# Mixing stage: splits moved into the neighbouring stages, branch weights asked for earlier, first output products moved to its end

**Profiler page.** The page is one execution under the profiler, slowest core; times in us unless marked ns, Lnnn a source line. Parts: engine busy times, 40 slices in busy tenths (PEclk is TensorE's granted clock), DMA queues, the critical chain, the costliest instruction groups (busy, mean ns, idle before and its releaser), DMA issues. The chain is left out here.

```text
span 1931.7 us, 24170 instructions
## 1 busy us (share of the span) xinstructions
PE 1775.5 (92%) x8818; PEld 1362.4 (71%) x8818; DVE 1426.3 (74%) x2014; ACT 907.3 (47%) x1143; POOL 227.1 (12%) x165
## 2 busy tenths in 40 slices
PE   7999999989999999999998879939999999999980
PEld 7768877767777777777776657736777777777760
DVE  5678666678788886677626665568999999999966
ACT  5533111133334444334435440017777777877752
POOL 1100000030000030000001320001122212211103
PEclk9999999999999999999998989959999999999995
DMA  4111121112443321312205641077999999999937
GB/s 191 66 44 50 41 86 64 46 46 69 149 140 123 110 65 47 135 61 93 69 30 201 234 173 44 33 293 285 391 397 400 398 399 397 403 395 396 405 134 280
DMA packets 75644, 356.64 MB, mean 185 GB/s; under 512 B 8521, under 2 KB 11081, under 8 KB 49193
## 3 DMA queue, kind: packets, MB, share of 16 engines
q1 hardware_dynamic: 66088, 321.97, 44.6%
q0 software_dynamic: 5888, 20.97, 3.4%
q10 hardware_dynamic: 3584, 12.58, 1.6%
HBM read 299.53 MB, written 55.97 MB: 184 GB/s over the span
## 5 line engine op out<-in xcount | busy, mean ns | idle before, releaser
L2206 DVE TENSOR_TENSOR wa_lo<-wa,w_hi 128x2048 fp32r<-128x2048 f32 x128 | 289.8, 2286 | 15.5 <-ACT w_hi L2119 14.1
L2119 ACT ACTIVATE w_hi<-wa 128x2048 fp32r<-128x2048 f32 x128 | 244.6, 1915 | 63.1 <-PE psum L2064 36.4
L1363 PE MATMUL psum<-h_hi,w_hi 128*128 128x512 f32 x512 | 226.0, 441 | 2.5 <-ACT gate_out L1174 1.6
L1363 PE MATMUL psum<-h_hi,w_lo 128*128 128x512 f32 x512 | 204.5, 399 | 0.0
L1363 PE MATMUL psum<-h_lo,w_hi 128*128 128x512 f32 x512 | 203.2, 397 | 0.0
L167 DVE MAX8 top<-sel 128x8 f32<-128x384 f32 (+5 forms) x192 | 171.2, 892 | 3.5
L2213 DVE TENSOR_TENSOR wb_lo<-wd,w_hi 128x2048 fp32r<-128x2048 f32 x64 | 143.9, 2289 | 34.6 <-ACT w_hi L2128 34.6
L2048 PE MATMUL psum<-w_hi,xT_hi 128*96 128x512 f32 x512 | 164.6, 402 | 5.1 <-DVE wa_lo L2206 5.1
L165 DVE MATCH_REPLACE8 sel<-top,sel 128x384 f32<-128x384 f32 (+5 forms) x192 | 168.2, 876 | 0.0
L2048 PE MATMUL psum<-wa_lo,xT_hi 128*96 128x512 f32 x512 | 161.2, 396 | 0.0
L2048 PE MATMUL psum<-w_hi,xT_lo 128*96 128x512 f32 x512 | 160.8, 395 | 0.0
(11 more groups left out here) (361 smaller groups left out, 3465.3 us busy)
## 6 DMA issues: line engine op xcount, KB each, us to landing
wa<-expert_up SPq DMA_DIRECT2D x128, 1024.0 KB, 10.2
wd<-expert_down SPq DMA_DIRECT2D x64, 1024.0 KB, 10.4
w<-w_gate SPq DMA_DIRECT2D x32, 512.0 KB, 4.1
gate_pre<-gate_out SPq DMA_DIRECT2D x64, 256.0 KB, 3.9
gate<-gate_pre SPq DMA_DIRECT2D x32, 512.0 KB, 4.8
ys<-yo ACTq DMA_DIRECT2D x32, 384.0 KB, 6.9
w<-w_T SPq DMA_DIRECT2D x18, 512.0 KB, 3.7
ys<-zeros SPq DMA_DIRECT2D x7, 1152.0 KB, 5.9
```

The lines of the kernel that those rows point to most:

```text
L1363: ins = nc.tensor.matmul(psum[:, 7, :], w[:, k, :], x[:, k, half * 512:(half + 1) * 512], start=(n == 0), stop=(n == BURST - 1))
L2119: nc.scalar.activation(hi_a(j, q).rearrange("p c m n -> p (c m n)"), wa[j][q][:, :, :, :].rearrange("p c m n -> p (c m n)"), ACT.Copy).the ...
L2206: nc.vector.tensor_tensor(wa_lo[j][q][:, :, :, :].rearrange("p c m n -> p (c m n)"), wa[j][q][:, :, :, :].rearrange("p c m n -> p (c m n)" ...
```

**Old kernel.**

| what | us |
|---|---|
| median of 3 runs (1931.39 to 1932.65) | 1932.52 |
| the profiled execution's own time | 1933.49 |
| its span in the profile | 1931.7 |
| TensorE busy (92%) | 1775.5 |
| VectorE busy (74%) | 1426.3 |
| ScalarE busy (47%) | 907.3 |
| first product of `mix` starts, us from the span's start | 1028.4 |
| last product of `mix` starts | 1128.0 |
| first product with w_out starts | 1139.7 |

**Task.**

```python
branches = jnp.stack([y_a, y_b, y_c, y_d], axis=2)             # each (b, s, 256)
up = jnp.einsum('bsnw,nwd->bsnd', branches, w_branch)
gates = jax.nn.sigmoid(jnp.einsum('bsd,de->bse', h, w_gate)).reshape(b, s, N_BRANCH, d)
mixed = jnp.sum(gates * up, axis=2)
x = x + jnp.einsum('bsd,de->bse', mixed, w_out)
h2 = rmsnorm(x, norm_ffn_g)
return x + hier_moe(h2, rgw, rgb, rew, reb, w1, w3, w2)
```

**Patch.** The high and low parts of the branch weights of d = 0 are made at the end of `attend`. The y are split in 16 pieces of 512 columns, where there were 8 of 1024, and each group of products of d = 0 waits for its own piece. Branch weights of d + 1 are asked for at the first gate load of tile d, once the products of tile d - 1 are done, where it was the third gate load. The eight pieces of w_out are split inside `mix`: on ScalarE behind the last sigmoid, on VectorE between and behind the last four gate multiplications. Behind the last branch product, TensorE makes the products of token tile 0 with w_out for the first seven of eight row tiles; `route` makes the eighth. In the diff, `s.w_out_hi`, `s.w_high` and the like are the former tiles and semaphores of `route`, made in `mix` now.

```diff
+        s.wb_lo = [sb(f"wb_lo{i}", [P, 4, 2, P], 192 + 4 * i, F32R) for i in range(2)]
+        s.wb_hi = [sb(f"wb_hi{i}", [P, 4, 2, P], (200, 172)[i], F32R) for i in range(2)]
...
+                if u == NU - 2:
+                    act.wait_ge(mix_in, 64)
+                    nc.scalar.activation(s.wb_hi[0][:, :, :, :], s.wb[0][:, :, :, :], ACT.Copy).then_inc(wb_split, 1)
...
+                if u == NU:
+                    dve.wait_ge(wb_split, 1)
+                    nc.vector.tensor_tensor(s.wb_lo[0][:, :, :, :], s.wb[0][:, :, :, :],
+                                            s.wb_hi[0][:, :, :, :].bitcast(F32), ALU.subtract)
...
+    def out_part(t, h, k):
+        toks, cols = slice(t * P, (t + 1) * P), slice(h * 512, (h + 1) * 512)
+        for i, (x, w) in enumerate(((mix_hi, s.w_out_hi), (mix_hi, s.w_out_lo), (mix_lo, s.w_out_hi))):
+            ins = nc.tensor.matmul(psum[:, 2 * (t % 2) + h, :], x[:, k, toks], w[:, k, cols],
+                                   start=(k == 0 and i == 0), stop=(k == KC - 1 and i == 2))
+        return ins
+    s.out_part = out_part
+    pieces = [(n, k, h) for n in order for h in range(2) for k in range(2)]
...
-                if c % 4 == 2 and c // 4 + 1 < KC:
+                if c % 4 == 0 and c // 4 + 1 < KC:
                     d = c // 4 + 1
                     sp.wait_ge(up_ready, 4 * (d - 1))
                     sp.dma_start(wb[d % 2][:, :, :, :], a["w_branch"][d]).then_inc(wb_in[d % 2], 16)
                 if c in (8, 16):
                     h = c // 16
-                    sp.wait_ge(y_low, KC)
+                    sp.wait_ge(y_low, 4 * 4)
                     sp.dma_start(w_out[:, :, h * 512:(h + 1) * 512],
...
-                pe.wait_ge(wb_low, d + 1)
-                if d == 0:
-                    pe.wait_ge(y_low, 2 * m + 2)
+                if d:
+                    pe.wait_ge(wb_low, d)
                 if c >= 4:
                     pe.wait_ge(up_used, c - 3)
                 w_h, w_l = (w[d % 2][:, "ABCD".index(n), :, :] for w in (wb_hi, wb_lo))
                 for h in range(2):
                     cols = slice(h * 512, (h + 1) * 512)
                     for k in range(2):
+                        if d == 0:
+                            pe.wait_ge(y_low, pieces.index((n, k, h)) + 1)
                         for r, (w, x) in enumerate(((w_h, y_hi[n]), (w_h, y_lo[n]), (w_l, y_hi[n]))):
                             ins = nc.tensor.matmul(psum[:, 2 * (c % 4) + h, :], w[:, k, :], x[:, k, cols],
                                                    start=(k == 0 and r == 0), stop=(k == 1 and r == 2))
                 ins.then_inc(up_ready, 1)
+            pe.wait_ge(up_used, 4 * KC - 3)
+            for h in range(2):
+                for k in range(KC - 1):
+                    if h == 0:
+                        pe.wait_ge(mix_low, k + 1)
+                    if k % 2 == 0:
+                        pe.wait_ge(s.w_low, halves.index((h, k)) + 1)
+                    s.out_part(0, h, k)
...
+            def high_w(n):
+                h, k = halves[n]
+                act.wait_ge(s.w_out_in[h], 16)
+                cols = slice(h * 512, (h + 1) * 512)
+                nc.scalar.activation(s.w_out_hi[:, k:k + 2, cols], w_out[:, k:k + 2, cols], ACT.Copy
+                                     ).then_inc(s.w_high, 1)
+
+            for n, k, h in pieces:
+                cols = slice(h * 512, (h + 1) * 512)
+                nc.scalar.activation(y_hi[n][:, k, cols], raw[n][:, k, cols], ACT.Copy).then_inc(y_high, 1)
...
-            high_mix(KC - 1)
+            for n in range(KC):
+                act.wait_ge(up_ready, 4 * KC - 3 + min(n, 3))
+                high_w(n)
+                if n == 5:
+                    high_mix(KC - 1)
...
-            low_b(0)
-            for i, n in enumerate(order):
-                for k in range(2):
-                    dve.wait_ge(y_high, 2 * i + k + 1)
-                    nc.vector.tensor_tensor(y_lo[n][:, k, :], raw[n][:, k, :], y_hi[n][:, k, :].bitcast(F32),
-                                            ALU.subtract).then_inc(y_low, 1)
+            def low_w(n):
+                h, k = halves[n]
+                dve.wait_ge(s.w_high, n + 1)
+                cols = slice(h * 512, (h + 1) * 512)
+                nc.vector.tensor_tensor(s.w_out_lo[:, k:k + 2, cols], w_out[:, k:k + 2, cols],
+                                        s.w_out_hi[:, k:k + 2, cols].bitcast(F32), ALU.subtract).then_inc(s.w_low, 1)
+
+            for i, (n, k, h) in enumerate(pieces):
+                cols = slice(h * 512, (h + 1) * 512)
+                dve.wait_ge(y_high, i + 1)
+                nc.vector.tensor_tensor(y_lo[n][:, k, cols], raw[n][:, k, cols], y_hi[n][:, k, cols].bitcast(F32),
+                                        ALU.subtract).then_inc(y_low, 1)
             low_b(1)
...
+                if d == KC - 1 and m < 3:
+                    low_w(m)
+            for n in range(3, KC):
+                low_w(n)
+                if n == 5:
+                    low_mix(KC - 1)
...
-            for i, (h, k) in enumerate(halves):
-                dve.wait_ge(w_high, i + 1)
-                cols = slice(h * 512, (h + 1) * 512)
-                nc.vector.tensor_tensor(w_lo[:, k:k + 2, cols], w_out[:, k:k + 2, cols],
-                                        w_hi[:, k:k + 2, cols].bitcast(F32), ALU.subtract).then_inc(w_low, 1)
             dve.wait_ge(gain_in, 16)
...
-                    for k in range(KC):
-                        if t == 0 and k % 2 == 0:
-                            pe.wait_ge(w_low, halves.index((h, k)) + 1)
-                        toks, cols = slice(t * P, (t + 1) * P), slice(h * 512, (h + 1) * 512)
-                        for i, (x, w) in enumerate(((mix_hi[:, k, toks], w_hi), (mix_hi[:, k, toks], w_lo),
-                                                    (mix_lo[:, k, toks], w_hi))):
-                            ins = nc.tensor.matmul(psum[:, 2 * (t % 2) + h, :], x, w[:, k, cols],
-                                                   start=(k == 0 and i == 0), stop=(k == KC - 1 and i == 2))
+                    for k in range(KC) if t else (KC - 1,):
+                        ins = s.out_part(t, h, k)
                 ins.then_inc(out_ready, 1)
```

More of the change, by code:

```diff
@@ L987, in attend @@
     yT_stored, c_in, a_in = sem("yT_stored"), sem("c_in"), sem("a_in")
-    mix_in = sem("mix_in")
+    mix_in, wb_split = sem("mix_in"), sem("wb_split")
     NB = NT * NH
@@ L1436, in mix @@
     wb = s.wb
-    wb_lo = [sb(f"wb_lo{i}", [P, 4, 2, P], 192 + 4 * i, F32R) for i in range(2)]
-    wb_hi = [sb(f"wb_hi{i}", [P, 4, 2, P], (172, 200)[i], F32R) for i in range(2)]
+    wb_lo, wb_hi = s.wb_lo, s.wb_hi
     gate = [sb(f"gate{i}", [P, SEQ], 160 + 4 * i) for i in range(3)]
@@ L1443, in mix @@
     s.mix_hi = mix_hi = sb("mix_hi", [P, KC, SEQ], 128, F32R)
-    s.w_out = w_out = sb("w_out", [P, KC, DM], 64)
+    w_out = sb("w_out", [P, KC, DM], 64)
+    s.w_out_lo, s.w_out_hi = sb("w_out_lo", [P, KC, DM], 64, F32R), sb("w_out_hi", [P, KC, DM], 0, F32R)
+    s.w_high, s.w_low = sem("wo_high"), sem("wo_low")
+    s.halves = halves = [(h, k) for h in range(2) for k in range(0, KC, 2)]
     s.w_out_in = [sem(f"w_out_in{i}") for i in range(2)]
@@ L1509, in high_mix @@
                 nc.scalar.activation(mix_hi[:, d, :], mixT[:, d, :], ACT.Copy).then_inc(mix_high, 1)
-            high_b(0)
-            for n in order:
-                for k in range(2):
-                    nc.scalar.activation(y_hi[n][:, k, :], raw[n][:, k, :], ACT.Copy).then_inc(y_high, 1)
+            def high_w(n):
[7 more added lines that the diff above has]
+                nc.scalar.activation(y_hi[n][:, k, cols], raw[n][:, k, cols], ACT.Copy).then_inc(y_high, 1)
             high_b(1)
@@ L1522, in _ @@
                 nc.scalar.activation(gate[c % 3][:, :], gate[c % 3][:, :], ACT.Sigmoid).then_inc(sig_ready, 1)
-            high_mix(KC - 1)
+            for n in range(KC):
[3 more added lines that the diff above has]
+                    high_mix(KC - 1)
         @block.gpsimd
         def _(pool):
-            pool.wait_ge(y_low, KC)
+            pool.wait_ge(y_low, 4 * 4)
             for d in range(KC):
@@ L1538, in low_b @@
             def low_b(d):
-                dve.wait_ge(wb_high, d + 1)
+                dve.wait_ge(wb_high, d)
                 nc.vector.tensor_tensor(wb_lo[d % 2][:, :, :, :], wb[d % 2][:, :, :, :],
@@ L1573, in _ @@
                     nc.vector.tensor_tensor(prod[pc][:, :], prod[pc][:, :], prod[pa][:, :], ALU.add).then_inc(pair_two, 1)
-            low_mix(KC - 1)
+                if d == KC - 1 and m < 3:
[4 more added lines that the diff above has]
+                    low_mix(KC - 1)
 def route(nc, a, s):
@@ L1581, in route @@
     NBLK = NE + N_OV
[L1583 to L1587, removed]
     gain = sb("gain2", [P, DM], 160)
@@ L1671, in _ @@
         def _(act):
-            for h, k in halves:
-                act.wait_ge(s.w_out_in[h], 16)
```

(2 more changed lines are left out.)

**Forecast.** TensorE was taken to set the pace in the mixing stage. About 10 us gained (3 us head, about 7 us middle) less 4 us lost in the tail gave 6 us net: 1926.5 us, range 1920.5 to 1931.5.

**Effect.** Slower: a run takes 0.72% more time than it did.

The changed kernel takes 1945.83 us in the median of 6 runs (1942.77 to 1948.38), beside 1931.41 us for the kernel before (1929.77 to 1932.65): a ratio of 1.0072, 95% interval 1.0061 to 1.0082. It is 14.4 us slower. The profiled execution took 1945.7 us, its span is 1943.8 us.

The account below looks back on a forecast made before the run.

Parts of the forecast that it names:

- the tail: Behind the last branch's first VectorE product: later block end and late gain delay the first norm and TensorE; 4 us lost.
- The head: Before TensorE's first product in the mixing stage: moved weight and y splits take 3 us of its 8.4 us wait.
- The middle: Later waits for split branch weights: earlier request removes most of 7.8 us, with weight-load waits about 7 us in all.
- a little: Deduction from the about 7 us gain, for the two w_out loads now in front of a gate; no figure given.
- VectorE's stand in front of its first w_out split: From 1121.74 + 1.22 VectorE stops for that split, made by ScalarE after its last sigmoid at 1127.52 + 1.06.
- 13 further operations of about 1.15 us: VectorE's remaining work, putting the block's end near 23 us behind the last branch's first product, before 14.3 us.
- The way to the other side: Slower case: VectorE's stall grows, delayed gate loads eat the middle gain, late gain decides alone: 1937 us; slower had chance 0.08.

**Why the prediction was wrong.**

**What was forecast.** 1926.5 us, by 10 us gained up to VectorE's first gate multiplication of the last column tile, and 4 us lost behind it, in the tail. Measured: 2.5 us lost up to there and 11.9 us in the tail, together 14.4 us slower.

**The main cause is the tail.** With the w_out splits and the whole first output product put back into the next block, and all else as changed, the kernel took 1934.6 us, not 1945.8 us. The tail loses in two ways. VectorE works in order: the first split of w_out stands ahead of three gate multiplications and waits 6.6 us for ScalarE, whose own order puts all sigmoids first. Moving the splits behind these multiplications, and nothing else, gave 1939.3 us. And the next block asks for x (eight loads) and then the gain of the norm only when the mixing block has ended, which is now 31.1 us after the last tile's first gate multiplication, where it was 15.5 us. The gain lands 14.1 us after that end, and TensorE, which has the output product behind it by then, waits 7.3 us for the normed rows. Asking for the gain ahead of x, and nothing else, gave 1937.6 us. Each of these two edits was run alone, so it is not shown that their gains add. Before the change the same 14 us were hidden: 26.6 us went by there up to the first transposes, 24.2 us of them with TensorE busy.

**The head was forecast rightly.** TensorE's first wait was to fall by 3 us and fell from 8.4 to 5.1 us. At the last tile, 1.9 us of that are left: with the old request for branch weights and all else as changed, the last tile's first gate multiplication comes 96.1 us after the start of the mixing block, where it came 98.0 us after it.

**The middle failed: about 7 us were to come from the earlier request for branch weights.** The step that failed is that the waits for split branch weights would go once the weights land early. The weights did land early, but TensorE still waited 8.8 us (7.8 us before). The split stands in VectorE's order behind the second gate multiplication of a tile, and this one waited for its gate: VectorE's waits for gates rose from 11.3 to 20.6 us.

The forecast also took TensorE for the engine that sets the pace in the mixing block. Two stretches, from the first gate multiplication to the last tile's first, before and after, show VectorE in that place (length of the stretch, then the busy time of TensorE, its weight loads, VectorE, ScalarE and GpSimd, the granted clock, the share of the transfer engines and GB/s):

```profile
1036.17:1121.74 85.57, 77.77 (x332) 62.85 (x331) 58.13 (x48) 39.13 (x40) 31.13 (x13) 0.98 0.70 250
```

```profile
1033.65:1122.35 88.70, 79.69 (x330) 63.89 (x330) 67.88 (x48) 39.72 (x40) 36.70 (x13) 0.94 0.72 242
```

In the changed kernel VectorE was busy for 67.9 us of 88.7 us and waited for gates in the rest; it waited 0.3 us for TensorE, where it was 3.3 us. Its 13.4 us of waits for the high parts of branch weights went, as the early landing was to bring. In their place it waited 10.2 us longer for gates (20.6 us, before 10.4 us in this stretch) and was busy for 9.8 us more.

The first of these two has to do with the order of transfers. The prediction saw that the 2 MB loads of w_out would sit in front of a gate, and put it down as "a little"; with eight loads of 512 KB instead, in the kernel with its tail put back, the two worst waits fell from 6.55 and 6.21 us to 1.9 and 1.8 us, and the time fell by 8.6 us, from 1934.6 to 1926.1 us. The second, VectorE's longer busy time, was not foreseen. Before, VectorE had to wait 1.2 to 3.4 us for branch weights just when GpSimd made an addition; with that wait gone, VectorE's split of the mixed rows runs into this addition and takes 3.4 us for 1.2 us, once a tile. With this split moved behind the tile's last addition, again with the tail put back, it took 1.2 us again and the time fell by 2.8 us, from 1934.6 to 1931.8 us.

**The tail was right in its mechanism and wrong in size.** VectorE's stand in front of its first w_out split was sized well: 5.6 us to the end of the last sigmoid, and one copy of ScalarE's behind it; it took 6.62 us. The term that was mis-sized is "13 further operations of about 1.15 us", which put the end of the block at 23 us behind the end of the last tile's first gate multiplication; it came at 29.8 us (1123.57 to 1153.41), and this makes 6.8 of the 7.9 us by which the tail was missed. Two groups of VectorE operations were held up by GpSimd's additions (3.40 us for one split of mixed rows, 5.65 us for three of w_out, together 4.4 us more than at 1.15 us each), and TensorE needed another 2.8 us behind VectorE's last split (1150.62 to 1153.41). It stood several times for a split in this part and ran it mostly at the lower of its two clocks (1.2 GHz): there its products follow each other by 0.43 us in place of 0.23 us, and the granted clock over the stretch was 0.73:

```profile
1122.35:1153.40 31.05, 20.76 (x62) 14.62 (x60) 21.62 (x16) 12.87 (x13) 8.90 (x3) 0.73 0.13 37
```

(the stretch from the last tile's first gate multiplication to the end of the block in the changed kernel, in the same form as above). That the gain would land 14.2 us into the next block (measured 14.1 us) and hold up TensorE, which then restarts at the lower clock, was right; the restart shows in the loop over token tiles behind it, which takes 100.8 us at a granted clock of 0.91, before 97.7 us at 0.95. The way to the other side was named, at 1937 us: VectorE's stand was to grow, which it did not, the waits for gates were to eat the middle's gain, which they did, and the late gain was to decide alone, some 4.5 us above the time before; the tail cost 11.9 us.

**What to carry to other kernels.**

When work moves across a block's end, look at what starts at that end: loads that were hidden behind the work are bare once the work is gone, so move their issue with it, or at least ask first for what the first consumer waits for. An operation put into an engine's stream early costs all that is behind it the time of its own last input; put it where that input has arrived. Before asking for data sooner, see which transfers will then stand in front of which, and cut a large one into pieces of the size of those that must pass.

**What the runs showed of the hardware that was not expected.**

Transfers of one queue held each other up: one gate of 512 KB, issued at 1052.19 us behind 2.5 MB, landed 8.1 us after its issue, where two gates issued between 1108 and 1111 us landed in 3.7 us (median), and w_out in 512 KB pieces brought VectorE's wait for such a gate down to 1.9 us. The Trainium skill (DMA: Bandwidth & Descriptors, Queues, rings and completion order) says that a transfer engine takes the descriptors of one queue in the order of its ring; the trace agrees, with the 8.1 us.

VectorE's fp32 subtraction of two tiles in SBUF and GpSimd's addition took turns. GpSimd's addition takes 2.34 us with VectorE idle (before, at 1132.31 us); in the changed kernel, issued 0.16 us behind a VectorE split of 1.22 us it lasted 3.31 us, and the VectorE split behind it lasted 3.43 us, to 1.1 us past the addition's end (1117.81 to 1118.90). A gate multiplication, with one input in PSUM, kept its 1.22 us beside an addition (1122.35 and 1122.57 us). The Trainium skill (SBUF — State Buffer, Who interferes with whom) has a VectorE instruction with two SBUF inputs contend with a GpSimd instruction that reads SBUF, calls the contention an exclusive lock, and lets the order of issue decide which of the two blocks; by these rows the trace agrees.
